# RMS-norm in the FFN half of an encoder block: 1/sqrt by bit trick and Newton steps on VectorE, two token tiles at a time

## The chip, the cores and the metric

The kernel runs on the 8 cores of one Trainium2 chip. Each core takes one batch element of 4096 tokens and works alone; nothing is exchanged. The time of an execution is that of its slowest core, in microseconds. A core has five instruction queues that run in order, each on its own engine: TensorE (PE, with its weight loads PEld), VectorE (DVE), ScalarE (ACT), GpSimd (POOL) and SyncE (SP, which only issues DMAs here). They meet through semaphores.

## The reference, cut to what matters

```python
def rms_norm(x, g):
    xf = x.astype(jnp.float32)
    y = xf * lax.rsqrt(jnp.mean(xf * xf, axis=-1, keepdims=True) + EPS)
    return (y * g.astype(jnp.float32)).astype(x.dtype)

def conv_ffn(h, w_up, w_dw, b_dw, w_down):
    u = causal_dwconv(h @ w_up, w_dw, b_dw)          # width 3
    val, gt = jnp.split(u, 2, axis=-1)
    return (jax.nn.gelu(gt) * val) @ w_down
...
    x = x + gt_m * rms_norm(token_mixer(...), g_post_mix[l])
    h = rms_norm(x, g_pre_ffn[l]) * (1.0 + sc_f) + sh_f
    y = conv_ffn(h, w_up[l], w_dw_ffn[l], b_dw_ffn[l], w_down[l])
    x = x + gt_f * rms_norm(y, g_post_ffn[l])
```

Per core the FFN half is 4096 x 1024 times 1024 x 5632, and 4096 x 2816 times 2816 x 1024.

## The kernel before, in words

The program has three stages, split by barriers. Stage 0 computes the modulation vectors. Stage 1 (token mixing) writes its result x1 to HBM. Stage 2 (the FFN, from about 2390 us to the end) is the one that the change touches. It walks over 16 tiles of 256 tokens (`mt`), and in each over 22 channel steps (`c`). A step is:

- `up_and_chain` (L826 to L862): 16 matmuls of 128x256 into one of three PSUM banks (4 to 6); ACT copies the two halves out (L841) and puts the two halo columns in front (L844); POOL saves the next halo (L846) and does the first tap of the width-3 convolution (L853); DVE does the other two (L856, L859). So a step has two of each of these.
- `gelu_prod` of the step before: one Gelu on ACT (L868), one product on DVE (L871).
- `down` (L880), four matmuls of 128x512 that accumulate in PSUM banks 0 to 3. They come four steps late, and those of the first seven steps of a tile all come at step 10, because banks 0 to 3 still hold the tile before.

At step 3 of the next tile comes `postnorm` for the tile that was finished: for each of its two halves of 128 tokens (`s`), ACT squares the 128x1024 result in PSUM and sums it (L890), DVE makes mean plus eps (L893), ACT takes the Sqrt (L897), DVE the reciprocal (L898), DVE scales the result (L899) and adds it to x1 (L902), and SP stores it. At step 8 `prenorm` does the same to the next tile's x1, up to the scaled copy x2n: L368, L371, L374, L375, L377. At step 13 `prenorm_b` transposes the two halves of x2n on PE (L385) and ACT (L390) and DVE (L396) take turns in copying them to h2T, one 128x128 block each.

The order on each engine is the order in which the Python program records the operations. A small recorder (`Sched`) adds a semaphore wait for every dependency, also for one between two instructions of the same engine, PE excepted:

```python
    def _need(self, e, key, val, waits):
        if key == e and e == "pe":
            return
```

Of the kernel before, what the change touches and what calls it, by code (L numbers as in the profile page):

```python
# [197 lines left out]
def _build_nc(NT=NT):  # L198
# [25 lines left out]
    with ExitStack() as es:  # L224
        S = Sched(nc, es)

        def ck(n):
# [18 lines left out]
        psum = es.enter_context(nc.psum_tensor("ps_all", [128, 4096], F32))
        bk = [Buf("bank%d" % i) for i in range(8)]
        bank = lambda i: psum[:, i * 512:(i + 1) * 512]
        V_QB8, V_HGLB, V_HGAB, V_WDWH, V_GLNH, V_BLNH = 0, 4, 8, 24, 148, 152
        A1, B1, A2, B2 = 0, 8, 16, 24  # L250
# [7 lines left out]
             reads=[b_onesf], writes=[b_onesf])  # L258
# [15 lines left out]
        with ExitStack() as s0:  # L274
# [512 lines left out]
        with ExitStack() as p2:  # L787
# [94 lines left out]
                            start=(c == 0), stop=(c == 21)), reads=[b_pr, b_wdn[c]], writes=[bk[bi]])  # L882

            def postnorm(mt, cur):
                for s in range(2):
                    j = 2 * mt + s
                    x1t, b_x1t = cur[s]
                    pm = psum[:, 2 * s * 512:(2 * s + 2) * 512]
                    ss, b_ss = small_rot.get()
                    S.op("act", lambda e, pm=pm, ss=ss: e.activation(out=junk[:], in_=pm, func=AF.Square, accum_out=ss),  # L890
                         reads=[bk[2 * s], bk[2 * s + 1]], writes=[b_junk, b_ss])
                    r1, b_r1 = small_rot.get()
                    S.op("dve", lambda e, ss=ss, r1=r1: e.tensor_scalar(out=r1, in0=ss, scalar1=1.0 / D, scalar2=EPS,  # L893
                                                                        op0=ALU.mult, op1=ALU.add),
                         reads=[b_ss], writes=[b_r1])
                    r2, b_r2 = small_rot.get()
# [17 lines left out]
            for mt in range(NT):  # L914
                h2T, b_h2 = tiles_h.pop(mt)
                for c in range(22):
                    up_and_chain(mt, c, h2T, b_h2)
                    if c >= 1:
                        gelu_prod(mt, c - 1)
                    elif mt >= 1:  # L920
                        gelu_prod(mt - 1, 21)
                    extra = max(0, D0 - c) if mt >= 1 else 0
                    pend.append((G + LAG + extra, seq, (lambda mt=mt, c=c: down(mt, c)))); seq += 1
                    if c == 21:
                        pend.append((G + LAG + extra, seq, (lambda mt=mt, cur=tiles_x[mt]: postnorm(mt, cur)))); seq += 1
                    ready = sorted([p_ for p_ in pend if p_[0] <= G], key=lambda p_: p_[1])
                    pend = [p_ for p_ in pend if p_[0] > G]
                    for p_ in ready:
                        p_[2]()
                    if c == 6 and mt + 1 < NT:  # L930
                        tiles_x[mt + 1] = [load_x1(2 * mt + 2), load_x1(2 * mt + 3)]
                    if c == 8 and mt + 1 < NT:
                        tiles_h[mt + 1] = h2_rot.get()
                        xas = [prenorm(x1_d, 2 * mt + 2 + s, tiles_x[mt + 1][s][0], tiles_x[mt + 1][s][1], xn_rot,
                                       tiles_h[mt + 1][0], tiles_h[mt + 1][1], s, A2, B2, split=True) for s in range(2)]
                    if c == 13 and mt + 1 < NT:
                        for s in range(2):
                            prenorm_b(xas[s][0], xas[s][1], tiles_h[mt + 1][0], tiles_h[mt + 1][1], s, A2, B2)
                    G += 1
# [77 lines left out]
```

How the kernel before makes its waits and increments, by code:

```python
        def run(e, eng):  # L132
            for rec in self.prog[e]:
                if rec[0] == "w":
                    key, val = rec[1], rec[2]
                    if isinstance(key, str):
                        eng.wait_ge(self.sem[key], rank[key][val])
                    else:
                        eng.wait_ge(self.dsem[key], val)
                elif rec[0] == "o":
                    ins = rec[1](eng)
                    if rec[2] in rank[e]:
                        ins.then_inc(self.sem[e], 1)
                else:
                    rec[1](eng).then_inc(self.dsem[rec[2]], 16)
```

## Time and profile before

| | us |
|---|---|
| time before, median of 2 runs | 3652.98 (3652.32 to 3653.64) |
| time of the profiled execution | 3655.35 |
| its span on the slowest core (core 3) | 3653.8 |
| spans of the eight cores | 3626.6 to 3653.8 |
| busy: PE / DVE / ACT / POOL | 2561.3 / 2302.9 / 1555.9 / 862.0 |

Busy time is summed over all stages. In stage 2 the slices of the page show DVE at seven tenths throughout, PE at six to eight, ACT at five, POOL at five to six, with the granted TensorE clock at 0.9 and more of its upper level (2.4 GHz). The mean granted clock over the whole span is 0.78 to 0.79 on all cores.

### The profile page before, as it was taken

The page shows a single profiled execution, that of the slowest core. Times are in us where ns is not written, and L with a number is a line of the kernel's source. Part 1 is how long each engine was busy: PE and PEld are TensorE (multiplying, and loading weights), DVE is VectorE, ACT ScalarE, POOL GpSimd, SP SyncE. Part 2 cuts the span into 40 slices and gives each one's busy share as a digit, 9 for nine tenths or more (in the row PEclk, how much of TensorE's full clock was granted, in tenths as well). Part 3 has the DMA queues.
Part 4 walks back from the last instruction along what each step waited for, and adds up shares of the span by engine and source line. Part 5 has one row for each costly group of instructions (what it writes and reads, how often), then busy time and mean ns, then how long its engine had stood idle before and what let it go on. Part 6 is the DMA issues. An engine that isn't in the chain of part 4 may idle for free.

```text
span 3653.8 us, 60280 instructions; the slowest of 8 cores (3626.6 to 3653.8 us)
## 1 busy us (share of the span) xinstructions
PE 2561.3 (70%) x17744; PEld 1723.2 (47%) x17744; DVE 2302.9 (63%) x5344; ACT 1555.9 (43%) x4005; POOL 862.0 (24%) x1585
## 2 busy tenths in 40 slices
PE   1146776876786786687677667177877887787787
PEld 1124544544454454454445444155555655555555
DVE  0277755665666665665666652077777777777777
ACT  0123433444344344434434333055555555555554
POOL 0100000000000000000000000265565665656565
PEclk8568857768767776876777777589998999999898
DMA  9830000000000000000000100921000000100000
GB/s 163 165 57 35 7 30 35 22 14 35 35 1 35 35 1 35 36 14 22 36 32 5 35 24 18 176 43 47 24 24 25 24 25 24 47 24 24 24 25 24
DMA packets 45798, 138.05 MB, mean 38 GB/s; under 512 B 4128, under 2 KB 4256, under 8 KB 45344
## 3 DMA queue, kind: packets, MB, share of 16 engines
q0 software_dynamic: 20272, 43.52, 7.6%
q1 hardware_dynamic: 25200, 90.67, 7.0%
q8 instruction: 145, 2.38, 0.3%
q14 instruction: 181, 1.48, 0.1%
HBM read 142.57 MB, written 35.13 MB: 49 GB/s over the span
## 4 chain that ended last, share of the span: by engine, by line
PE 44%; DVE 15%; ACT 13%; issue 12%; DMA 8%; POOL 5%; DVEq 1%; ACTq 1%; SPq 0%; POOLq 0%
PE ps_all L835 9%; PE ps_all L693 7%; PE ps_all L489 5%; PE ps_all L620 5%; PE ps_all L880 4%; POOL sb_g L853 4%; ACT sb_tg L708 3%; PE ps_all L630 2%; DMA sb_wa<-w_ada 2%; PE ps_all L519 2%; PE ps_all L740 2%; PE ps_all L656 2%; DMA sb_wup<-w_up 2%; DVE sb_g L856 2%; DVE sb_cacc L546 2%
## 5 line engine op out<-in xcount | busy, mean ns | idle before, releaser
L835 PE MATMUL ps_all<-sb_h2T,sb_wup 128*128 128x256 bf16 x5632 | 722.9, 287 | 104.7 <-ACT sb_us L841 80.4
L546 DVE SCALAR_TENSOR_TENSOR sb_cacc<-sb_u,sb_dv,sb_cacc 128x256 f32<-128x256 bf16 x1920 | 780.8, 478 | 0.0
L835 PEld LDWEIGHTS ps_all<-sb_h2T,sb_wup 128*128 128x128 bf16 x5632 | 574.9, 103 | 264.3 <-issue 126.5
L853 POOL TENSOR_SCALAR sb_g<-sb_us,sb_colv 128x256 f32<-128x256 f32 x704 | 569.1, 808 | 0.5 <-ACT sb_us L844 0.2
L592 POOL TENSOR_TENSOR sb_cacc<-sb_cacc,sb_stA 128x256 f32<-128x256 f32 x32 | 28.0, 876 | 1755.8 <-DVE sb_stA L585 1755.8
L859 DVE SCALAR_TENSOR_TENSOR sb_g<-sb_us,sb_colv,sb_g 128x256 f32<-128x256 f32 x704 | 371.0, 527 | 76.5 <-DVE sb_g L856 4.1
L856 DVE SCALAR_TENSOR_TENSOR sb_g<-sb_us,sb_colv,sb_g 128x256 f32<-128x256 f32 x704 | 336.9, 479 | 128.7 <-POOL sb_g L853 126.5
L880 PE MATMUL ps_all<-sb_wdn,sb_pr 128*128 128x512 bf16 x1408 | 352.5, 384 | 76.6 <-DVE sb_pr L871 76.6
L846 POOL COPY sb_halo<-sb_us 128x2 f32<-128x2 f32 x704 | 217.2, 309 | 497.6 <-ACT sb_us L844 493.9
L841 ACT ACTIVATE sb_us<-ps_all 128x256 f32<-128x256 f32 x704 | 262.9, 373 | 108.8 <-PE ps_all L835 100.0
L693 PE MATMUL ps_all<-sb_hT,sb_win 128*128 128x256 bf16 x2048 | 265.4, 287 | 37.3 <-ACT sb_tg L708 36.6
L693 PEld LDWEIGHTS ps_all<-sb_hT,sb_win 128*128 128x128 bf16 x2048 | 205.4, 103 | 93.1 <-issue 58.5
L620 PE MATMUL ps_all<-sb_QT,sb_KT 64*128 64x128 bf16 x1200 | 241.4, 277 | 0.0
L868 ACT ACTIVATE sb_g<-sb_g 128x256 f32<-128x256 f32 x352 | 146.7, 417 | 212.5 <-DVE sb_g L859 211.8
L880 PEld LDWEIGHTS ps_all<-sb_wdn,sb_pr 128*128 128x128 bf16 x1408 | 136.9, 99 | 198.9 <-issue 90.3
L740 PE MATMUL ps_all<-sb_wmo,sb_yT 128*128 128x512 bf16 x512 | 154.3, 469 | 102.3 <-DVE sb_xres L757 100.0
L708 ACT ACTIVATE sb_tg<-ps_all,sb_dv 128x256 f32<-128x256 f32 x256 | 121.7, 476 | 241.7 <-PE ps_all L693 206.4
L489 PE MATMUL ps_all<-sb_hT,sb_win 128*128 128x256 bf16 x1024 | 213.8, 380 | 11.8 <-ACT sb_tg L708 11.6
L519 PE MATMUL ps_all<-sb_hT,sb_win 128*128 128x256 bf16 x1024 | 140.2, 303 | 95.5 <-DVE sb_hT L396 51.9
L642 ACT ACTIVATE sb_PT<-ps_all,sb_constb 128x384 bf16<-128x384 f32 (+2 forms) x240 | 136.4, 568 | 104.3 <-PE ps_all L633 103.1
L871 DVE TENSOR_TENSOR sb_pr<-sb_g 128x256 bf16<-128x256 f32 x352 | 179.7, 510 | 0.4 <-ACT sb_g L868 0.3
L385 PE MATMUL ps_all<-sb_identb,sb_xn 128*128 128x128 bf16 x256 | 27.8, 275 | 207.6 <-DVE sb_xn L377 205.7
(139 smaller groups left out, 3541.9 us busy)
## 6 DMA issues: line engine op xcount, KB each, us to landing
sb_xin<-x SPq DMA_DIRECT2D x32, 512.0 KB, 5.1
sb_xres<-x SPq DMA_DIRECT2D x32, 512.0 KB, 3.4
x1s<-sb_xres SPq DMA_DIRECT2D x32, 512.0 KB, 2.7
sb_x2in<-x1s SPq DMA_DIRECT2D x32, 512.0 KB, 3.9
out<-sb_x2in SPq DMA_DIRECT2D x32, 512.0 KB, 2.7
sb_wa<-w_ada POOLq DMA_DIRECT2D x6, 2048.0 KB, 22.7
sb_wup<-w_up POOLq DMA_DIRECT2D x32, 352.0 KB, 24.6
sb_win<-w_in POOLq DMA_DIRECT2D x3, 2048.0 KB, 58.2
```

What stands on the lines that cost most here:

```text
L489: S.op("pe", lambda e, pb=pb, oc=oc, dc=dc: e.matmul(pb[:, 0:T], lhsT=win[:, dc, oc * 128:(oc + 1) * 128], rhs=hT[:, dc, :], start=(dc == ...
L546: S.op(eng, lambda e, cc=cc, k=k, wcol=wcol: e.scalar_tensor_tensor(out=cacc[:, cc, :], in0=u[:, cc, k:k + T], scalar=wcol, in1=cacc[:, cc ...
L620: S.op("pe", lambda e, so=so, i=i, po=po, hp=hp, rs=rs, ro=ro, s=s: e.matmul(psum[:, so + i * 128:so + (i + 1) * 128], lhsT=KT[po:po + 64, ...
L693: S.op("pe", lambda e, pg=pg, fc=fc, dc=dc, half=half, base=base: e.matmul(pg[:, half * T:(half + 1) * T], lhsT=win[:, dc, base + fc * 128 ...
L708: S.op("act", lambda e, pg=pg, tg=tg, half=half, fc=fc: e.activation(out=tg[:, half, :], in_=pg[:, half * T:(half + 1) * T], func=AF.Tanh, ...
L740: S.op("pe", lambda e, pm=pm, half=half, dc=dc, s=s: e.matmul(pm[:, half * 512:(half + 1) * 512], lhsT=yT[:, dc, s * 128:(s + 1) * 128], r ...
L835: S.op("pe", lambda e, pu=pu, half=half, cch=cch, dc=dc, h2T=h2T: e.matmul(pu[:, half * T:(half + 1) * T], lhsT=wup[:, dc, cch * 128:(cch ...
L841: S.op("act", lambda e, pu=pu, half=half, us=us: e.activation(out=us[:, 2:T + 2], in_=pu[:, half * T:(half + 1) * T], func=AF.Identity), r ...
L853: S.op("pool", lambda e, us=us, a=a, w0=w0, bc=bc: e.tensor_scalar(out=a[:], in0=us[:, 0:T], scalar1=w0, scalar2=bc, op0=ALU.mult, op1=ALU ...
L856: S.op("dve", lambda e, us=us, a=a, w1=w1: e.scalar_tensor_tensor(out=a[:], in0=us[:, 1:T + 1], scalar=w1, in1=a[:], op0=ALU.mult, op1=ALU ...
L859: S.op("dve", lambda e, us=us, a=a, w2=w2: e.scalar_tensor_tensor(out=a[:], in0=us[:, 2:T + 2], scalar=w2, in1=a[:], op0=ALU.mult, op1=ALU ...
L880: S.op("pe", lambda e, bi=bi, s=s, half=half, pr=pr, c=c: e.matmul(bank(bi), lhsT=pr[:, s * 128:(s + 1) * 128], rhs=wdn[:, c, half * 512:( ...
```

## The change

In stage 2 the Sqrt on ACT and the reciprocal on DVE go away. `rstd_from` takes both halves of a tile at once: two squares on ACT that write the two columns of a 128x2 buffer, then on DVE one mean-plus-eps and `rsqrt_dve`, which makes a first guess with a shift and a subtraction on the bits of the number and improves it with three Newton rounds of four operations. `postnorm` calls it once per tile and then scales and adds the two halves; at step 8 it is called once for the next tile and `scale_xn` scales the two halves. Only the very first tile's prenorm still goes the old way, and stage 1 is as it was.

```diff
+        def rsqrt_dve(v, b_v, n):
...
+            S.op("dve", lambda e: e.tensor_scalar(out=ti, in0=v.bitcast(I32), scalar1=1, scalar2=None,
+                                                  op0=ALU.arith_shift_right), reads=[b_v], writes=[b_ti])
+            S.op("dve", lambda e: e.tensor_scalar(out=y.bitcast(I32), in0=ti, scalar1=-1, scalar2=0x5f3759df,
+                                                  op0=ALU.mult, op1=ALU.add), reads=[b_ti], writes=[b_y])
+            for _ in range(3):
+                S.op("dve", lambda e: e.tensor_tensor(out=t, in0=y, in1=y, op=ALU.mult), reads=[b_y], writes=[b_t])
+                S.op("dve", lambda e: e.tensor_tensor(out=t, in0=t, in1=v, op=ALU.mult), reads=[b_t, b_v], writes=[b_t])
+                S.op("dve", lambda e: e.tensor_scalar(out=t, in0=t, scalar1=-0.5, scalar2=1.5, op0=ALU.mult, op1=ALU.add),
+                     reads=[b_t], writes=[b_t])
+                S.op("dve", lambda e: e.tensor_tensor(out=y, in0=y, in1=t, op=ALU.mult), reads=[b_y, b_t], writes=[b_y])
+            return y, b_y
+        def rstd_from(srcs, eps):
...
+            for s_, (ap_, bufs_) in enumerate(srcs):
+                S.op("act", lambda e, ap_=ap_, s_=s_, ssp=ssp: e.activation(out=junk[:], in_=ap_, func=AF.Square,
+                                                                           accum_out=ssp[:, s_:s_ + 1]),
...
             def postnorm(mt, cur):
+                pms = [psum[:, 2 * s * 512:(2 * s + 2) * 512] for s in range(2)]
+                rq, b_rq = rstd_from([(pms[s], [bk[2 * s], bk[2 * s + 1]]) for s in range(2)], EPS)
...
-                    S.op("act", lambda e, r1=r1, r2=r2: e.activation(out=r2, in_=r1, func=AF.Sqrt), reads=[b_r1], writes=[b_r2])
-                    S.op("dve", lambda e, r2=r2: e.reciprocal(out=r2, in_=r2), reads=[b_r2], writes=[b_r2])
...
-                        xas = [prenorm(x1_d, 2 * mt + 2 + s, tiles_x[mt + 1][s][0], tiles_x[mt + 1][s][1], xn_rot,
-                                       tiles_h[mt + 1][0], tiles_h[mt + 1][1], s, A2, B2, split=True) for s in range(2)]
+                        tx_ = tiles_x[mt + 1]
+                        rq, b_rq = rstd_from([(tx_[0][0][:], [tx_[0][1]]), (tx_[1][0][:], [tx_[1][1]])], EPS)
+                        xas = [scale_xn(tx_[s][0], tx_[s][1], xn_rot, rq[:, s:s + 1], b_rq) for s in range(2)]
```

How the instructions stand on two engines at a postnorm in the middle of stage 2. On DVE before, between the last product of the step (L871) and the next step's first tap (L856):

```order
L871 TENSOR_TENSOR sb_pr<-sb_g 128x256
L893 TENSOR_SCALAR sb_small<-sb_small 128x1
L898 RECIPROCAL sb_small<-sb_small 128x1
L899 SCALAR_TENSOR_TENSOR ps_all<-ps_all,sb_small,sb_GF 128x1024
L902 TENSOR_TENSOR sb_x2in<-ps_all,sb_x2in 128x1024
L893 TENSOR_SCALAR sb_small<-sb_small 128x1
L898 RECIPROCAL sb_small<-sb_small 128x1
L899 SCALAR_TENSOR_TENSOR ps_all<-ps_all,sb_small,sb_GF 128x1024
L902 TENSOR_TENSOR sb_x2in<-ps_all,sb_x2in 128x1024
L856 SCALAR_TENSOR_TENSOR sb_g<-sb_us,sb_colv,sb_g 128x256
```

On DVE now, from the product (L914 in the changed file) through the first Newton round:

```order
L914 TENSOR_TENSOR sb_pr<-sb_g 128x256
L398 TENSOR_SCALAR sb_rs_f<-sb_rs_f 128x2
L377 TENSOR_SCALAR sb_rs_i<-sb_rs_f 128x2
L379 TENSOR_SCALAR sb_rs_f<-sb_rs_i 128x2
L382 TENSOR_TENSOR sb_rs_f<-sb_rs_f 128x2
L383 TENSOR_TENSOR sb_rs_f<-sb_rs_f 128x2
L384 TENSOR_SCALAR sb_rs_f<-sb_rs_f 128x2
L386 TENSOR_TENSOR sb_rs_f<-sb_rs_f 128x2
```

The last four come two times more, then the two scalings and the two additions stand as before, L934 and L937. The two pairs of small operations have become one row of fifteen, each of which needs the one ahead of it; at the prenorm the same fifteen stand ahead of the two scalings to x2n (L404). In all 31 such rows replace 31 times four small operations.

On ACT before, at the same postnorm:

```order
L868 ACTIVATE sb_g<-sb_g 128x256
L890 ACTIVATE sb_junk,sb_small<-ps_all 128x1024
L897 ACTIVATE sb_small<-sb_small 128x1
L890 ACTIVATE sb_junk,sb_small<-ps_all 128x1024
L897 ACTIVATE sb_small<-sb_small 128x1
L841 ACTIVATE sb_us<-ps_all 128x256
L844 ACTIVATE sb_us<-sb_halo 128x2
```

And now:

```order
L911 ACTIVATE sb_g<-sb_g 128x256
L393 ACTIVATE sb_junk,sb_rs_f<-ps_all 128x1024 x2
L884 ACTIVATE sb_us<-ps_all 128x256
L887 ACTIVATE sb_us<-sb_halo 128x2
L884 ACTIVATE sb_us<-ps_all 128x256
```

The two squares stand together, and behind them ACT goes straight on to the next step's copies from PSUM; nothing on ACT waits for DVE between them any more.

## Rows read from the trace of the kernel before

**Rows 1.** Stretches of one tile of stage 2: busy time by engine (instructions), clock, DMA.
```profile
core 3: us, PE busy (x) PEld busy (x) DVE busy (x) ACT busy (x) POOL busy (x), PEclk, DMA share, GB/s
3101.18:3109.15 7.97, 2.93 (x19) 2.02 (x18) 5.48 (x9) 5.38 (x12) 1.38 (x4) 0.77 0.16 66
3109.15:3121.53 12.38, 12.13 (x78) 8.09 (x76) 11.34 (x27) 6.67 (x23) 9.33 (x16) 0.87 0.37 130
...
3126.65:3139.92 13.27, 5.38 (x43) 3.52 (x40) 11.49 (x25) 6.87 (x23) 9.43 (x18) 0.99 0.00 1
3139.92:3149.65 9.73, 6.23 (x44) 4.86 (x45) 2.75 (x10) 4.48 (x12) 0.82 (x4) 0.66 0.01 2
3149.65:3180.84 31.19, 31.19 (x246) 23.74 (x244) 28.34 (x61) 17.29 (x57) 25.10 (x46) 1.00 0.01 1
```

**Rows 2.** Timeline of DVE at that postnorm: start, length, instruction, idle before and releaser.
```profile
3101.18 0.14 DVE L893 TENSOR_SCALAR sb_small<-sb_small 128x1 f32<-128x1 f32 x1
3103.00 0.16 DVE L898 RECIPROCAL sb_small<-sb_small 128x1 f32<-128x1 f32 x1 [1.68 <-ACT sb_small L897]
3103.27 1.29 DVE L899 SCALAR_TENSOR_TENSOR ps_all<-ps_all,sb_small,sb_GF 128x1024 f32<-128x1024 f32 x1
...
3105.81 0.14 DVE L893 TENSOR_SCALAR sb_small<-sb_small 128x1 f32<-128x1 f32 x1
...
3109.15 0.48 DVE L856 SCALAR_TENSOR_TENSOR sb_g<-sb_us,sb_colv,sb_g 128x256 f32<-128x256 f32 x1
```

**Rows 3.** Timeline of ACT at the same postnorm.
```profile
3098.82 1.01 ACT L890 ACTIVATE sb_junk<-ps_all 128x1024 bf16<-128x1024 f32 x1
3099.72 0.19 ACT L890 ACTIVATION_READ_ACCUMULATOR sb_junk<-ps_all 128x1 f32 x1
3101.40 1.28 ACT L897 ACT_TABLE_LOAD   x1 [1.49 <-DVE sb_small L893]
...
3106.05 0.20 ACT L897 ACTIVATE sb_small<-sb_small 128x1 f32<-128x1 f32 x1 [2.14 <-DVE sb_small L893]
```

**Rows 4.** Timeline of PE in the same tile, the rows with long waits.
```profile
3107.29 7.87 PE L835 MATMUL ps_all<-sb_h2T,sb_wup 128*128 128x256 bf16 x48 [5.04 <-ACT sb_us L841]
...
3133.68 0.61 PE L385 MATMUL ps_all<-sb_identb,sb_x2n 128*128 128x128 bf16 x8
3143.42 1.01 PE L385 MATMUL ps_all<-sb_identb,sb_x2n 128*128 128x128 bf16 x8 [9.13 <-DVE sb_h2T L396]
```

**Rows 5.** Timeline of DVE at the prenorm of the same tile.
```profile
3121.53 0.15 DVE L371 TENSOR_SCALAR sb_small<-sb_small 128x1 f32<-128x1 f32 x1
...
3123.62 0.75 DVE L377 TENSOR_SCALAR sb_x2n<-sb_x2in,sb_small 128x1024 bf16<-128x1024 f32 x1
...
3126.65 0.48 DVE L856 SCALAR_TENSOR_TENSOR sb_g<-sb_us,sb_colv,sb_g 128x256 f32<-128x256 f32 x1 [0.68 <-POOL sb_g L853]
...
3129.60 0.49 DVE L856 SCALAR_TENSOR_TENSOR sb_g<-sb_us,sb_colv,sb_g 128x256 f32<-128x256 f32 x1 [0.53 <-POOL sb_g L853]
```

**Rows 6.** Groups by line, 2450 to 3654 us: count, busy, mean, idle before, releaser.
```profile
L868 ACT ACT_TABLE_LOAD x29 | 37.2, 1283 | 0.5
...
L897 ACT ACT_TABLE_LOAD x16 | 20.5, 1283 | 24.0 <-DVE sb_small L893 24.0
...
L898 DVE RECIPROCAL sb_small<-sb_small 128x1 f32<-128x1 f32 x32 | 5.2, 163 | 33.2 <-ACT sb_small L897 33.2
...
L375 DVE RECIPROCAL sb_small<-sb_small 128x1 f32<-128x1 f32 x28 | 4.6, 164 | 29.1 <-ACT sb_small L374 29.1
```

**Rows 7.** Timeline of DVE in stage 0, small operations, each waiting for the last.
```profile
100.06 0.17 DVE L342 COPY sb_modc<-sb_modT 128x8 f32<-128x8 f32 x1
100.34 0.17 DVE L343 SCALAR_TENSOR_TENSOR sb_modc<-sb_modT,sb_colv 128x8 f32<-128x8 f32 x1
```

**Rows 8.** Timeline of DVE: one tap without and one beside POOL work.
```profile
3109.73 0.48 DVE L859 SCALAR_TENSOR_TENSOR sb_g<-sb_us,sb_colv,sb_g 128x256 f32<-128x256 f32 x1
...
3115.76 0.59 DVE L859 SCALAR_TENSOR_TENSOR sb_g<-sb_us,sb_colv,sb_g 128x256 f32<-128x256 f32 x1
```

**Rows 9.** Timeline of POOL beside the second of these.
```profile
3115.35 0.73 POOL L853 TENSOR_SCALAR sb_g<-sb_us,sb_colv 128x256 f32<-128x256 f32 x1
```

More of the change, by code:

```diff
@@ L8 @@
 BF16 = mybir.dt.bfloat16
+I32 = mybir.dt.int32
 AF = mybir.ActivationFunctionType
@@ L364, in _build_nc @@
         tp_rot_i = [0]
+        rs_i = sb(es, "rs_i", [128, 16], I32)
+        rsi_rot = Rot([rs_i[:, 2 * i:2 * i + 2] for i in range(8)])
+        rs_f = sb(es, "rs_f", [128, 64], F32)
+        rsf_rot = Rot([rs_f[:, 2 * i:2 * i + 2] for i in range(32)])
+        def rsqrt_dve(v, b_v, n):
+            ti, b_ti = rsi_rot.get()
+            y, b_y = rsf_rot.get()
+            t, b_t = rsf_rot.get()
+            ti, y, t = ti[:, 0:n], y[:, 0:n], t[:, 0:n]
+            S.op("dve", lambda e: e.tensor_scalar(out=ti, in0=v.bitcast(I32), scalar1=1, scalar2=None,
[9 more added lines that the diff above has]
+            return y, b_y
@@ new lines, in rstd_from @@
+        def rstd_from(srcs, eps):
+            n = len(srcs)
+            ssp, b_ssp = rsf_rot.get()
+            for s_, (ap_, bufs_) in enumerate(srcs):
+                S.op("act", lambda e, ap_=ap_, s_=s_, ssp=ssp: e.activation(out=junk[:], in_=ap_, func=AF.Square,
+                                                                           accum_out=ssp[:, s_:s_ + 1]),
+                     reads=bufs_, writes=[b_junk, b_ssp])
+            rp, b_rp = rsf_rot.get()
+            rp = rp[:, 0:n]
+            S.op("dve", lambda e: e.tensor_scalar(out=rp, in0=ssp[:, 0:n], scalar1=1.0 / D, scalar2=eps,
+                                                  op0=ALU.mult, op1=ALU.add), reads=[b_ssp], writes=[b_rp])
+            return rsqrt_dve(rp, b_rp, n)
@@ L366, in prenorm, with scale_xn @@
+        def scale_xn(xin, b_xin, xn_rot, rcol, b_r):
+            xn, b_xn = xn_rot.get()
+            S.op("dve", lambda e, xn=xn, xin=xin, rcol=rcol: e.tensor_scalar(out=xn[:], in0=xin[:], scalar1=rcol,
+                                                                            scalar2=None, op0=ALU.mult),
+                 reads=[b_xin, b_r], writes=[b_xn])
+            return xn, b_xn
         def prenorm(src_d, j, xin, b_xin, xn_rot, hT, b_hT, s, Acol, Bcol, split=False):
@@ L887, in postnorm @@
                     x1t, b_x1t = cur[s]
[L888 to L896, printed above, removed]
-                    S.op("act", lambda e, r1=r1, r2=r2: e.activation(out=r2, in_=r1, func=AF.Sqrt), reads=[b_r1], writes=[b_r2])
-                    S.op("dve", lambda e, r2=r2: e.reciprocal(out=r2, in_=r2), reads=[b_r2], writes=[b_r2])
-                    S.op("dve", lambda e, pm=pm, r2=r2: e.scalar_tensor_tensor(
-                        out=pm, in0=pm, scalar=r2, in1=GF[:], op0=ALU.mult, op1=ALU.mult),
-                        reads=[bk[2 * s], bk[2 * s + 1], b_r2, b_GF], writes=[bk[2 * s], bk[2 * s + 1]])
+                    pm = pms[s]
+                    S.op("dve", lambda e, pm=pm, rq=rq, s=s: e.scalar_tensor_tensor(
+                        out=pm, in0=pm, scalar=rq[:, s:s + 1], in1=GF[:], op0=ALU.mult, op1=ALU.mult),
+                        reads=[bk[2 * s], bk[2 * s + 1], b_rq, b_GF], writes=[bk[2 * s], bk[2 * s + 1]])
                     S.op("dve", lambda e, pm=pm, x1t=x1t: e.tensor_tensor(out=x1t[:], in0=pm, in1=x1t[:], op=ALU.add),
```

## The prediction, made before the changed kernel was run

> **What bounds the kernel now.** I read the spans of the cores first: all eight lie close together, so one core stands for all. Then the stretches of one tile of stage 2, then the timelines of DVE, ACT and PE inside it. The tile shown runs from one postnorm to the next, 3101.18 to 3180.84 us, 79.66 us, and falls in two parts with different bounds [rows 1]. In its last 31.19 us PE is busy for 31.19: there PE is the bound. In the first 48.5 us PE waits: 5.04 us for a copy on ACT, and 9.13 us for the copies to h2T on DVE, whose transposes it had reached at 3133.68 while DVE came to them at 3139.92 [rows 1, 4]. So from the postnorm to the end of those copies DVE sets the pace, and PE is six microseconds ahead of it. What DVE loses or saves there moves the start of the PE-bound part one for one.
>
> The change edits two places, both in the DVE-bound part. **The postnorm** takes DVE 7.97 us, from 3101.18 to 3109.15 [rows 2]. Of these the two big operations take 3105.81 less 3103.27 = 2.54 us per half, 5.08 for both. The other 2.89 us are small operations and two waits for ACT's Sqrt. The first wait is 1.68 us, since a table load of 1.28 stands ahead of the Sqrt [rows 2, 3]; the second is shorter. Over sixteen postnorms the waits come to 33.2 us, over fourteen prenorms to 29.1, so 2.08 us a time in both [rows 6]: the tile shown is typical. **The prenorm** runs from 3121.53 to 3126.65, 5.12 us with 0.68 of waiting for POOL at its end, and costs 0.53 more at 3129.60, where POOL is again late because ACT was held up: 5.65 us [rows 5].
>
> **The change part by part.** What goes: the Sqrts, their waits, their table loads, the reciprocals. Thus 2.89 us of the postnorm and, of the prenorm's 5.65, all but the two scalings to x2n, 0.75 each [rows 5]: 5.65 less 1.50 = 4.15.
>
> What comes, per place: fifteen small operations on DVE in one dependent row. Call the time from one start to the next p. No row shows a 128x2 operation on integers or in such a row. The nearest are three: a reciprocal of 128x1, behind which the dependent operation starts 0.27 later [rows 2]; dependent 128x8 operations of stage 0, 0.28 apart, of which 0.17 is the operation and the rest the wait for the one ahead [rows 7]. If nothing but the operation's own length counted, p would be 0.14, the length of L893 [rows 2]. From the other side, a tap beside a POOL operation took 0.59 instead of 0.48, 0.11 more [rows 8, 9]; on every one of the fifteen that makes 0.28 + 0.11 = 0.39. I take 0.275, since those rows have the same recorder and the same kind of dependency; the row is then 4.1 us.
>
> Does the row start in time? It needs the second square. The first begins at 3098.82 and has its sum at 3099.91 [rows 3]. A second right behind it is through at about 3101.0 to 3101.1, an estimate from twice that distance; DVE comes at 3101.18. So the second square is hidden, by a hair. At the prenorm I count it as hidden too. Only at the very last postnorm, where nothing else is left, does DVE wait for it, 1.1 us.
>
> The sum, with sixteen postnorms and fifteen prenorms:
> - postnorms: 16 x (15 p - 2.89) + 1.1 = 16 x 1.235 + 1.1 = 20.9 us
> - prenorms: 15 x (15 p - 4.15) = 15 x (-0.025) = -0.4 us
> - together 465 p - 107.4 = **20.5 us more**.
>
> The sign changes at p = 0.231. At 0.14 the sum is -42, at 0.39 it is +74.
>
> What ACT gains lies beside this path. It is free some 5 us earlier at a postnorm: now it stands 2.14 us waiting for the second L893 [rows 3]. It will copy for two more steps, POOL will run two steps ahead, and PE loses its 5.04 us stop at once. But ACT's next Gelu needs DVE's taps, which stand behind the postnorm on DVE, so PE's stop comes back a few microseconds later with the same end. Its cover is the six microseconds by which PE is ahead at the transposes; if PE needed them, through a lower clock after the longer stop (the granted clock is 0.77 and 0.87 in the two stretches from the postnorm on, 1.00 in the PE-bound part [rows 1]), each tile would lose what goes beyond. I cost it at nothing. The two loads per tile ahead of a Gelu I also cost at nothing beyond the 0.68 and 0.53 above.
>
> POOL's operations now fall beside the small ones, eight at each place. They are the same operations as before, only earlier, so I add nothing in the sum. The Trainium skill ("SBUF — State Buffer", section "SBUF: two separate sides") says that DVE in a two-port mode or with two SBUF inputs and GpSimd share one port pair, and that the one who comes second is blocked for the whole instruction of the other. The rows above show a delay of 0.11 beside a POOL operation of 0.73, which is less than that, but for a long operation that may have met only the end of POOL's; no run here shows it for short ones. It is the third rival.
>
> **Against which time.** The sum goes on the profiled execution, 3655.35 (its span 3653.8 and 1.5 around it): 3675.9. That execution lies 2.4 above the median of the runs, 3652.98, so I say **3673**.
>
> **The rivals.**
> - *A cheap row.* The small operations follow each other with little or no gap, p between 0.14 and 0.23. For it: the two stalls on ACT really go. Against: both kinds of dependent rows show the gap. At p = 0.16 the sum is -33: 3620. Chance 0.16, spread over 3610 to 3650.
> - *The loads' whole price comes back.* Per tile four loads of 1.283 us go, two ahead of a Sqrt and two ahead of a Gelu; 62 of them over the stage are 79.5 us: 3573. For it: PE waits for ACT at every postnorm, 5.04 us [rows 4]. Against: the loads ahead of a Sqrt are already in the waits above, and behind those ahead of a Gelu DVE has work. Chance 0.04. The Trainium skill ("ScalarE: Activation LUTs", section "Rules for kernel authors") asks to group functions by table set and to budget about 2.7 us for a switch; the rows have 1.283.
> - *POOL blocks the row (slower).* Each of the four POOL multiplies that fall into a row holds one small operation for its whole length, 0.73 us [rows 9]. That is 2.9 us per row and 31 rows, 90 us: 3763. It decides from p = 0.39 on average, where the sum passes 2%. For it: DVE's taps do grow beside POOL. Against: they grow by 0.11. In part I give it 0.15, spread over 3700 to 3765, half of it beyond 2%.
> - *The loads stay.* If Square needed another table than Gelu, ACT would still load. Against: the first square follows a Gelu with no load between [rows 3]. DVE's path would be the same, 3673. Chance 0.03.
> - My forecast, 3650 to 3700, has 0.62.
>
> **Range and chances.** 3635 to 3710 leaves out half of the cheap rows (0.08), the loads' whole price (0.04) and half of the blocked rows (0.08). Two per cent, about what a measurement of this kernel can tell from no change, is 73 us: 3580 to 3726. Faster than that has only the second rival, 0.04; slower half of the third, 0.07; the rest, 0.89, is between.
>
> **What would show it.** In the changed profile: no table loads and no Sqrt in stage 2 behind the first tile; two squares back to back on ACT; fifteen small DVE operations 0.27 to 0.28 apart; 9.2 us from the first of them to the next tap at a postnorm instead of 7.97, and 5.6 at a prenorm with no wait for POOL behind it; PE's stop at the postnorm later but not gone; the last 31 us of a tile unchanged. It is wrong if the small operations stand closer or further apart than 0.25 to 0.30, if PE reaches the transposes after DVE, or if the PE-bound part changes its length.

## The result, and the profile after

The changed kernel takes 1.0094 times as long as the kernel before on the same chip, 95% interval 1.0062 to 1.0125. On 3652.98 us that is 34 us more (23 to 46), about 3687 us, where 20.5 more and 3673 were forecast. (Disturbed executions are left out of all ratios here, which leaves two of the kernel before on this chip.) The profiled execution of the changed kernel took 3690.84 us, 35.5 more than that of the kernel before.

Here are the stretches of one tile of the changed kernel, from one postnorm to the next: start and end, length, then the busy time of each engine, PE's granted clock, DMA share and GB/s. They answer to [rows 1].

```profile
core 0: us, PE busy (x) PEld busy (x) DVE busy (x) ACT busy (x) POOL busy (x), PEclk, DMA share, GB/s
3118.26:3127.94 9.68, 4.75 (x44) 4.01 (x41) 7.80 (x20) 2.07 (x9) 2.75 (x8) 0.88 0.14 55
3127.94:3140.10 12.16, 8.56 (x45) 5.64 (x47) 11.11 (x26) 6.58 (x20) 6.72 (x12) 0.67 0.37 130
3140.10:3146.33 6.23, 6.23 (x40) 3.81 (x39) 4.41 (x17) 2.35 (x11) 2.75 (x8) 1.00 0.01 3
3146.33:3158.77 12.44, 5.23 (x44) 3.79 (x42) 11.03 (x26) 4.87 (x17) 6.92 (x12) 0.91 0.00 1
3158.77:3168.76 9.99, 6.40 (x40) 4.82 (x42) 2.75 (x9) 4.47 (x12) 0.81 (x3) 0.61 0.01 2
3168.76:3200.20 31.44, 31.28 (x245) 23.97 (x246) 28.04 (x61) 18.57 (x60) 24.48 (x46) 1.00 0.00 1
```

The postnorm (first row) grew from 7.97 to 9.68 us and the prenorm (third) from 5.12 to 6.23. The five steps behind the prenorm shrank from 13.27 to 12.44: DVE no longer waits there for POOL. The PE-bound part is 31.44 us, and was 31.19. Means over the fourteen full tiles, taken from DVE's timeline, follow; "row" is the time from the first small operation to the first scaling, and a prenorm is counted with DVE's wait ahead of it:

| us per tile | row | postnorm | 5 steps | prenorm | 5 steps | h2T copies | PE-bound part | tile |
|---|---|---|---|---|---|---|---|---|
| before | 2.10 | 7.98 | 12.35 | 5.13 | 12.78 | 9.81 | 31.67 | 79.72 |
| changed | 4.62 | 9.71 | 12.26 | 6.16 | 12.22 | 9.81 | 31.69 | 81.86 |

So a postnorm costs 1.73 more, sixteen of them 27.7 us; a prenorm with the steps behind it 1.03 - 0.56 = 0.47 more, fifteen of them 7.0. That is the result. The table has the slowest core of each profile. Over all eight cores the tile went from 79.31 to 81.91 us, and the PE-bound part grew a little too, from 31.50 to 31.71.

DVE's timeline at that postnorm (start, length, instruction, idle before and releaser) answers to [rows 2]:

```profile
3118.26 0.16 DVE L398 TENSOR_SCALAR sb_rs_f<-sb_rs_f 128x2 f32<-128x2 f32 x1
3118.53 0.17 DVE L377 TENSOR_SCALAR sb_rs_i<-sb_rs_f 128x2 int32<-128x2 int32 x1
...
3119.07 0.16 DVE L382 TENSOR_TENSOR sb_rs_f<-sb_rs_f 128x2 f32<-128x2 f32 x1
3119.34 0.26 DVE L383 TENSOR_TENSOR sb_rs_f<-sb_rs_f 128x2 f32<-128x2 f32 x1
3119.80 0.17 DVE L384 TENSOR_SCALAR sb_rs_f<-sb_rs_f 128x2 f32<-128x2 f32 x1 [0.20 <-DVE sb_rs_f L383]
...
3120.63 0.41 DVE L383 TENSOR_TENSOR sb_rs_f<-sb_rs_f 128x2 f32<-128x2 f32 x1
...
3121.44 0.27 DVE L386 TENSOR_TENSOR sb_rs_f<-sb_rs_f 128x2 f32<-128x2 f32 x1
...
3122.87 1.29 DVE L934 SCALAR_TENSOR_TENSOR ps_all<-ps_all,sb_rs_f,sb_GF 128x1024 f32<-128x1024 f32 x1
```

The operations that run undisturbed start 0.27 us apart, about as forecast (0.275). But three of the fifteen last 0.26, 0.41 and 0.27 us instead of 0.16, and so the row takes 4.61 us, 0.307 each, where 15 x 0.275 = 4.1 were counted. POOL's timeline of the same microseconds, which answers to [rows 9], shows what they meet:

```profile
3119.04 0.55 POOL L896 TENSOR_SCALAR sb_g<-sb_us,sb_colv 128x256 f32<-128x256 f32 x1
...
3120.48 0.56 POOL L896 TENSOR_SCALAR sb_g<-sb_us,sb_colv 128x256 f32<-128x256 f32 x1
...
3121.14 0.55 POOL L896 TENSOR_SCALAR sb_g<-sb_us,sb_colv 128x256 f32<-128x256 f32 x1
```

The DVE operation of 3119.34 ends at 3119.60, and the POOL multiply at 3119.59. The next pair ends at 3121.04 and 3121.04, the third at 3121.71 and 3121.69. Over the rows of the trace (30 of the 31 have POOL's work beside them), 109 small operations of the form TENSOR_TENSOR begin 0.14 to 0.38 us after the start of a POOL multiply, and all of them end within 0.035 us of the multiply's end. Those that begin in its first 0.08 us, like L382 at 3119.07, aren't held: none of these 86 small operations lasts over 0.20 us.

At the prenorm there is one thing more, in the first of these rows of DVE's timeline, which answer to [rows 5]:

```profile
3140.35 0.17 DVE L398 TENSOR_SCALAR sb_rs_f<-sb_rs_f 128x2 f32<-128x2 f32 x1 [0.25 <-ACT sb_junk L393]
...
3145.00 1.42 DVE L404 TENSOR_SCALAR sb_x2n<-sb_x2in,sb_rs_f 128x1024 bf16<-128x1024 f32 x2
3146.33 0.48 DVE L899 SCALAR_TENSOR_TENSOR sb_g<-sb_us,sb_colv,sb_g 128x256 f32<-128x256 f32 x1
```

DVE waits 0.25 us for the second square. The tap behind the scalings waits for nothing.

PE's waits of stage 2 (who for whom, us in all, times, longest):

```profile
PE ps_all L878 <- ACT sb_us L884: 127.3, 15, 9.0
PE ps_all L428 <- DVE sb_h2T L439: 127.0, 14, 9.5
```

At each postnorm PE now stops once for 8.5 us instead of 5.0 and some shorter waits [rows 4]. At the transposes it waits for DVE as long as before: 9.1 us a tile.

### The profile page after: what moved, and what is told of

Same layout as the page of the kernel before. It is cut to its first block, busy times and chain, and to the rows that moved or that the text cites. A ratio compares the mean times of both kernels' runs of the same rounds, so it can differ in the third digit from the quotient of the medians.

```text
span 3689.3 us, 60652 instructions; the slowest of 8 cores (3667.3 to 3689.3 us)
## 1 busy us (share of the span) xinstructions
PE 2530.2 (69%) x17620; PEld 1725.1 (47%) x17744; DVE 2371.6 (64%) x5685; ACT 1461.1 (40%) x3882; POOL 831.9 (23%) x1585
## 4 chain that ended last, share of the span: by engine, by line
PE 42%; DVE 19%; issue 13%; ACT 12%; DMA 8%; POOL 4%; DVEq 1%; ACTq 0%; SPq 0%; POOLq 0%
PE ps_all L878 9%; PE ps_all L736 7%; PE ps_all L532 5%; PE ps_all L663 4%; PE ps_all L923 4%; ACT sb_tg L751 3%; DVE sb_g L899 3%; POOL sb_g L896 2%; PE ps_all L673 2%; DMA sb_wa<-w_ada 2%; PE ps_all L562 2%; DVE sb_cacc L589 2%; DMA sb_xin<-x 2%; PE ps_all L783 2%; DMA sb_wup<-w_up 2%
## 5 line engine op out<-in xcount | busy, mean ns | idle before, releaser
L896 POOL TENSOR_SCALAR sb_g<-sb_us,sb_colv 128x256 f32<-128x256 f32 x704 | 547.3, 777 | 0.8 <-ACT sb_us L887 0.5
L923 PE MATMUL ps_all<-sb_wdn,sb_pr 128*128 128x512 bf16 x1311 | 327.8, 381 | 81.0 <-ACT sb_us L887 48.7
L889 POOL COPY sb_halo<-sb_us 128x2 f32<-128x2 f32 x704 | 208.8, 297 | 560.9 <-ACT sb_us L887 548.8
L911 ACT ACTIVATE sb_g<-sb_g 128x256 f32<-128x256 f32 x352 | 145.7, 414 | 410.6 <-DVE sb_g L902 410.4
L914 DVE TENSOR_TENSOR sb_pr<-sb_g 128x256 bf16<-128x256 f32 x352 | 180.5, 513 | 0.4 <-ACT sb_g L911 0.3
L428 PE MATMUL ps_all<-sb_identb,sb_xn 128*128 128x128 bf16 x256 | 28.4, 279 | 213.2 <-DVE sb_xn L420 211.0
```

Of the source, the lines that this page charges most:

```text
L896: S.op("pool", lambda e, us=us, a=a, w0=w0, bc=bc: e.tensor_scalar(out=a[:], in0=us[:, 0:T], scalar1=w0, scalar2=bc, op0=ALU.mult, op1=ALU ...
L923: S.op("pe", lambda e, bi=bi, s=s, half=half, pr=pr, c=c: e.matmul(bank(bi), lhsT=pr[:, s * 128:(s + 1) * 128], rhs=wdn[:, c, half * 512:( ...
```

## The experiments

Nine further kernels ran, and both kernels once more, on three chips: the first four share one, the next four another, the last three a third. Each ratio is to the kernel before on the same chip, with its 95% interval.

**One Newton step less: is the row on the path?** The third refinement of 1/sqrt is left out, and the row has eleven operations.

```
-            for _ in range(3):
+            for _ in range(2):
```

> Two Newton rounds instead of three (the third refinement of 1/sqrt is left out): 4 small operations fewer in each of the 31 rows. Theory A (DVE sets the pace from the postnorm to the copies to h2T, and the row costs what its 15 operations take on DVE, 4.6 us with POOL beside them): the row falls to 3.3 to 3.6 us, 1.1 to 1.3 us less, 31 times, 34 to 40 us; ratio to the kernel before 0.998 to 1.000. Rival B (the row is hidden and the 34 us came from somewhere else, such as the clock or the second square): ratio stays at 1.009.

Measured: 1.0021 [0.9993, 1.0048]. The row takes 3.56 us, 1.06 less; a tile 79.82. 31 rows x 1.06 are 33 us, and 1.0094 less 1.0021 is 27 (1.0118, of the changed kernel's second measurement below, would make it 35). So the row stands on the path with its full length. With 31 x 3.56 the forecast's own sum gives 3 us more than before; 1.0021 is 8, with 3 inside the interval. The ratio lies a little above the expected 0.998 to 1.000.

**POOL's first operation waits for the row's end: what stretches the row?**

```
+            pool_gate.append(b_y)
...
                     S.op("pool", lambda e, us=us, cch=cch: e.tensor_copy(...),
-                         reads=[b_us], writes=[b_halo[cch]])
+                         reads=[b_us] + pool_gate, writes=[b_halo[cch]])
```

> The changed kernel with one more dependency: the first POOL operation behind each row of small operations waits for the row's end, so that no POOL operation runs beside the row. Theory A (the row costs 15 x 0.27 = 4.05 us, and POOL beside it adds 0.57): row 4.05 to 4.1 us in both places, 31 x 0.55 = 17 us less than the changed kernel, ratio to the kernel before 1.004 to 1.006, a little more if POOL's lateness makes DVE wait behind the prenorm. Rival C (an operation with two inputs from a 128x2 buffer takes longer whatever POOL does): row stays at 4.6 us, ratio 1.009.

Measured: 1.0115 [1.0065, 1.0165]. The groups by line of this kernel (count, busy, mean in ns, idle before), then the same two of the changed kernel:

```profile
L384 DVE TENSOR_TENSOR sb_rs_f<-sb_rs_f 128x2 f32<-128x2 f32 x90 | 14.5, 162 | 9.6 <-DVE sb_rs_f L383 0.3
L387 DVE TENSOR_TENSOR sb_rs_f<-sb_rs_f 128x2 f32<-128x2 f32 x90 | 14.5, 161 | 10.1 <-DVE sb_rs_f L385 1.0
```

```profile
L383 DVE TENSOR_TENSOR sb_rs_f<-sb_rs_f 128x2 f32<-128x2 f32 x90 | 23.1, 257 | 9.4
L386 DVE TENSOR_TENSOR sb_rs_f<-sb_rs_f 128x2 f32<-128x2 f32 x90 | 19.2, 214 | 10.1 <-DVE sb_rs_f L384 1.0
```

(Line 384 here is line 383 there, and 387 is 386.) With POOL kept away, 257 and 214 ns become 162 and 161, the row takes 4.08 us and the postnorm 9.17 instead of 9.71. POOL is what stretched it. The whole kernel gained nothing all the same, where 17 us were expected. At the prenorm POOL's operations now fall beside the scalings; DVE's and then POOL's timeline of this kernel:

```profile
3136.29 1.42 DVE L407 TENSOR_SCALAR sb_x2n<-sb_x2in,sb_rs_f 128x1024 bf16<-128x1024 f32 x2
3138.24 0.49 DVE L903 SCALAR_TENSOR_TENSOR sb_g<-sb_us,sb_colv,sb_g 128x256 f32<-128x256 f32 x1 [0.53 <-POOL sb_g L900]
```

```profile
3136.38 0.71 POOL L892 COPY sb_halo<-sb_us 128x2 f32<-128x2 f32 x1 [6.02 <-DVE sb_rs_f L387]
3137.07 1.07 POOL L900 TENSOR_SCALAR sb_g<-sb_us,sb_colv 128x256 f32<-128x256 f32 x1
```

The copy takes 0.71 us instead of 0.18 and the multiply 1.07 instead of 0.55, and DVE waits 0.53 for them: the prenorm is 6.32, no shorter. Part of the rest went into the PE-bound part, 32.06 us (changed kernel on the next chip: 31.76). What POOL costs is thus known for a row, 0.54 us, but that the kernel is faster without it was not shown this way.

**The postnorm alone** has the new rstd; the prenorm is as before.

```
-                        rq, b_rq = rstd_from([...], EPS)
-                        xas = [scale_xn(...) for s in range(2)]
+                        xas = [prenorm(x1_d, 2 * mt + 2 + s, ..., split=True) for s in range(2)]
```

> The change at the postnorm alone; the prenorm as in the kernel before. Theory A: the postnorm stays at 9.7 us (1.73 us more than before, 15 times, and some 3 us at the end), the prenorm returns to 5.1 us and 0.5 us of waiting for POOL behind it: 28 to 30 us more than before, ratio 1.008. Rival D (the two places share a cost, for instance a PE that runs out of its lead only when both are longer): ratio clearly below 1.005.

Measured: 1.0090 [1.0063, 1.0118]. Postnorm 9.78, prenorm 5.14, tile 81.59. Most of the loss is the postnorm's, as in the table.

**The batch kept, the bit trick taken back:** one Sqrt on ACT and one reciprocal on DVE for both halves.

```
-            return rsqrt_dve(rp, b_rp, n)
+            S.op("act", lambda e: e.activation(out=rq, in_=rp, func=AF.Sqrt), reads=[b_rp], writes=[b_rq])
+            S.op("dve", lambda e: e.reciprocal(out=rq, in_=rq), reads=[b_rq], writes=[b_rq])
+            return rq, b_rq
```

> The batching alone, without the bit trick: two squares back to back, one 128x2 mean, one Sqrt on ACT for both halves, one reciprocal on DVE. Theory A: from the mean to the scaling DVE loses 2.1 us (0.27, the wait of 1.68 for table load and Sqrt less what is hidden, 0.27), once per place: postnorm 7.2 us instead of 7.97, prenorm 3.5 to 3.9 us instead of 5.12 with the wait for POOL behind it somewhat larger or gone. 16 x 0.8 and 15 x 1.4 to 1.9 make 34 to 41 us less than before, ratio 0.989 to 0.991. Rival E (the table loads themselves are what costs, wherever they stand): half of the loads ahead of a Sqrt are merged already before, so nothing changes, ratio 1.000.

Measured: 0.9948 [0.9916, 0.9980], faster than both kernels, and the lowest ratio of all that ran, though two of the later intervals overlap it. DVE's timeline at a postnorm:

```profile
3155.30 0.16 DVE L398 TENSOR_SCALAR sb_rs_f<-sb_rs_f 128x2 f32<-128x2 f32 x1
3157.14 0.17 DVE L403 RECIPROCAL sb_rs_f<-sb_rs_f 128x2 f32<-128x2 f32 x1 [1.68 <-ACT sb_rs_f L402]
3157.41 1.29 DVE L938 SCALAR_TENSOR_TENSOR ps_all<-ps_all,sb_rs_f,sb_GF 128x1024 f32<-128x1024 f32 x1
```

From the first small operation to the scaling 2.11 us pass, table load and wait included: less than half of the fifteen operations' 4.62. The postnorm takes 7.21, as expected; the prenorm 4.31, more than the 3.5 to 3.9 expected, with 12.29 behind it; the tile is 77.82. The expected ratio, 0.989 to 0.991, was lower. Besides the prenorm, the PE-bound part, 31.90 us, took back some 0.4 us per tile against the kernel before on the second chip (31.49).

**Both kernels again, on the second chip.** No edit.

> The kernel before, unchanged, for a profile on the same chip as the runs beside it. All theories: postnorm 7.97 us, prenorm 5.12, tile near 79.5 us; differences of the tile's time from the first profile can only lie in the PE-bound part or in the clock.

> The changed kernel, unchanged, once more and beside the others. Theory A: ratio to the kernel before 1.009 (34 us), postnorm 9.7 us, prenorm 6.2 us, rows of 4.6 us. If the ratio came out at 1.005 or below, the first one was chip noise and the forecast of 20 us was right as it stood.

Measured: the kernel before 3641.26 us in its one execution, tile 79.22; the changed kernel 1.0118 [1.0074, 1.0162], row 4.62, postnorm 9.71, prenorm 6.26, PE-bound part 31.76, tile 81.98. The chip changes nothing in the rows.

**The fifteen operations spread** one by one behind DVE's taps and products of the next three steps, the scalings after that, at both places. A call of drip() stands behind each tap and product on DVE.

```
+            def dv_(fn, reads, writes):
+                drip_q.append(lambda: S.op("dve", fn, reads=reads, writes=writes))
...
+                    drip()
...
-                        pend.append((G + LAG + extra, seq, (lambda mt=mt, cur=tiles_x[mt]: postnorm(mt, cur)))); seq += 1
+                        pend.append((G + LAG + extra, seq, (lambda mt=mt: post_a(mt)))); seq += 1
+                        pend.append((G + LAG + extra + 3, seq, (lambda mt=mt, cur=tiles_x[mt]: postnorm(mt, cur)))); seq += 1
```

> The same fifteen operations, but each put alone behind one of the DVE operations of the next three steps (at the postnorm steps 4 to 6, at the prenorm 9 to 11), the scalings behind them. Theory A1 (most of the 0.27 us of one is the wait for the one ahead, and it goes when other work stands between): an operation adds 0.05 to 0.16 us, a row 0.8 to 2.4 instead of 4.6, 31 x 2.2 to 3.8 = 70 to 118 us less than the changed kernel, ratio to the kernel before 0.977 to 0.990, unless PE becomes the bound on the way. Rival A2 (each operation takes a slot of 0.27 on DVE whatever stands around it): only the 0.57 beside POOL can change, ratio 1.004 to 1.010.

Measured: 1.0150 [1.0071, 1.0229], far from the 0.977 to 0.990 expected; the interval contains the changed kernel's 1.0118 on this chip, so it is not shown to be slower than that. The first part of the reason holds; DVE's timeline:

```profile
3036.04 0.47 DVE L907 SCALAR_TENSOR_TENSOR sb_g<-sb_us,sb_colv,sb_g 128x256 f32<-128x256 f32 x1
3036.43 0.15 DVE L392 TENSOR_SCALAR sb_rs_f<-sb_rs_f 128x2 f32<-128x2 f32 x1
3036.61 0.48 DVE L911 SCALAR_TENSOR_TENSOR sb_g<-sb_us,sb_colv,sb_g 128x256 f32<-128x256 f32 x1
3037.02 0.15 DVE L394 TENSOR_TENSOR sb_rs_f<-sb_rs_f 128x2 f32<-128x2 f32 x1
3037.09 0.48 DVE L907 SCALAR_TENSOR_TENSOR sb_g<-sb_us,sb_colv,sb_g 128x256 f32<-128x256 f32 x1
...
3047.04 0.48 DVE L911 SCALAR_TENSOR_TENSOR sb_g<-sb_us,sb_colv,sb_g 128x256 f32<-128x256 f32 x1
3047.44 0.48 DVE L907 SCALAR_TENSOR_TENSOR sb_g<-sb_us,sb_colv,sb_g 128x256 f32<-128x256 f32 x1
3048.02 0.48 DVE L911 SCALAR_TENSOR_TENSOR sb_g<-sb_us,sb_colv,sb_g 128x256 f32<-128x256 f32 x1
...
3057.75 0.48 DVE L907 SCALAR_TENSOR_TENSOR sb_g<-sb_us,sb_colv,sb_g 128x256 f32<-128x256 f32 x1 [6.61 <-POOL sb_g L904]
```

From tap L907 to L911, which needs its result, 0.57 us with a small operation between and 0.58 without: it costs nothing. From L911 to the next L907 it is 0.48 against 0.40: 0.08. But now DVE waits 6.61 us for POOL. PE's timeline and ACT's show two things that the deferral brought:

```profile
3044.16 0.59 PE L934 MATMUL ps_all<-sb_wdn,sb_pr 128*128 128x512 bf16 x2 [2.57 <-DVE sb_x2in L956]
3046.68 8.26 PE L934 MATMUL ps_all<-sb_wdn,sb_pr 128*128 128x512 bf16 x26 [1.94 <-DVE sb_x2in L956]
```

```profile
3052.77 1.06 ACT L401 ACTIVATE sb_junk<-sb_x2in 128x1024 bf16<-128x1024 f32 x1 [3.76 <-DMA sb_x2in<-x1s]
...
3055.03 1.06 ACT L401 ACTIVATE sb_junk<-sb_x2in 128x1024 bf16<-128x1024 f32 x1 [1.10 <-DMA sb_x2in<-x1s]
...
3056.08 0.37 ACT L892 ACTIVATE sb_us<-ps_all 128x256 f32<-128x256 f32 x1
```

The first is on PE: the postnorm reads PSUM banks 0 to 3, which the next tile's down products need, and PE waits 4.6 us a tile for them. That is not what DVE waits for: the four copies that ACT makes from 3056.08 on are of ups that PE had finished before those downs. The second is on ACT, and it is: the load of the next tile's x1 stands behind the store of the deferred postnorm in SP's queue, so ACT's squares of the prenorm wait for it (68.2 us over the stage, 27 times; the changed kernel has no such wait). The copies stand behind these squares on ACT, POOL's tap behind the copies, and DVE behind POOL.

**The Sqrt a step later, so that no engine waits for it:** squares and mean in one step (post_a), Sqrt in the next (post_b), reciprocal and scalings in the third; likewise at the prenorm.

```
+                        pend.append((G + LAG + extra, seq, (lambda mt=mt: post_a(mt)))); seq += 1
+                        pend.append((G + LAG + extra + 1, seq, (lambda mt=mt: post_b(mt)))); seq += 1
+                        pend.append((G + LAG + extra + 2, seq, (lambda mt=mt, cur=tiles_x[mt]: postnorm(mt, cur)))); seq += 1
```

> Both halves together as in the change, but Sqrt on ACT one step after the squares, reciprocal and scaling on DVE another step later (postnorm at steps 3, 4 and 5, prenorm at 8, 9 and 10), so that DVE waits for nothing. Theory A: DVE spends 0.27 + 0.27 for the mean and the reciprocal and then the scalings: postnorm 5.6 us instead of 7.97, prenorm 2.0 instead of 5.12 and 0.53 behind it; 16 x 2.35 and 15 x 3.65 are 92 us less than before, ratio 0.975; PE's lead at the transposes (6 us) may run out and give back a part, then 0.975 to 0.985. Rival F (the four table switches per tile, which stay, stop DVE wherever they stand, 1.28 us each): half of it is lost, ratio 0.988 or above.

Measured: 0.9954 [0.9918, 0.9989], less gain than expected and none over the pair of Sqrts; it lies where rival F had put it (0.988 or above). DVE's waits:

```profile
DVE sb_g L907 <- POOL sb_g L904: 86.8, 98, 1.3
...
DVE sb_rs_f L398 <- ACT sb_junk L393: 33.7, 16, 4.6
```

The waits for the Sqrt are gone, but those for POOL doubled (42.7 in the kernel before on that chip), and the second square is waited for 2.1 us a time, 2.92 at one prenorm. Here too ACT's squares wait for the load of x1, 31.2 us in all. The two rows together are some 74 us more waiting than in the kernel before, of the 92 us that were to be gained; 0.9954 is 17.

**Only the prenorm's row spread**, where no bank hangs on it; the edit is that of the spread kernel without the "+ 3".

> The fifteen operations of the prenorm alone put singly behind DVE operations of steps 9 to 11; the postnorm's row in one piece at step 3 as in the change, so that PSUM banks 0 to 3 come free as early as there. Theory A1 with a bound on PE (a spread operation adds about 0.08 us; the kernel that spread both lost because its postnorm freed the banks three steps later and PE stood for them): the prenorm's row costs 1.2 us instead of 4.6, 15 x 3.5 = 52 us less than the changed kernel, ratio to the kernel before 0.994 to 0.999. Rival A2 (the small operations cost their slots wherever they stand): ratio 1.008 to 1.012. Rival A3 (any scaling that comes later than in the change starves DVE, bank or not): ratio 1.005 or above.

Measured: 1.0036 [1.0003, 1.0070], 0.006 to 0.008 below the changed kernel: 21 to 30 us, half of what was expected; the interval does not exclude rival A3. (The expectation takes the banks as what cost the other spread kernel its gain; by the traces above it was the load of x1.) The tile is 80.20. DVE's waits for POOL grew from 31.5 us in the changed kernel to 56.5, which is about the half that is missing. One of them, in DVE's timeline, then in ACT's, and PE's at the transposes:

```profile
3036.73 0.48 DVE L907 SCALAR_TENSOR_TENSOR sb_g<-sb_us,sb_colv,sb_g 128x256 f32<-128x256 f32 x1 [1.73 <-POOL sb_g L904]
```

```profile
3033.99 1.06 ACT L401 ACTIVATE sb_junk<-sb_x2in 128x1024 bf16<-128x1024 f32 x1
...
3035.05 0.37 ACT L892 ACTIVATE sb_us<-ps_all 128x256 f32<-128x256 f32 x1
```

```profile
3046.47 0.61 PE L436 MATMUL ps_all<-sb_identb,sb_x2n 128*128 128x128 bf16 x8 [0.56 <-DVE sb_x2n L412]
```

ACT's two squares of the prenorm take it from 3032.77 to 3035.05. The next copies stand behind them, and POOL and DVE wait for these. In the changed kernel ACT and POOL lose the same time there, but DVE has its row to do meanwhile. At the transposes PE now waits for x2n: its lead of six microseconds is used up there.

**ACT does mean, eps and Sqrt in one instruction behind its squares;** DVE does the reciprocal and the scalings, one step later at both places (first kernel) or at the prenorm alone (second, with 0, 1 in the last line).

```
-            S.op("dve", lambda e: e.tensor_scalar(out=rp, in0=ssp[:, 0:n], scalar1=1.0 / D, scalar2=eps, ...
+            S.op("act", lambda e: e.activation(out=rp, in_=ssp[:, 0:n], func=AF.Sqrt, scale=1.0 / D, bias=epsc[:]), ...
...
+            POST_LATE, PRE_LATE = 1, 1
```

> No mean on DVE: ACT does two squares and at once one Sqrt with 1/D as its scale and eps as its bias, for both halves; DVE does one reciprocal and the scalings one step later (postnorm step 4, prenorm step 9), so that it waits for neither square nor Sqrt. Theory A: postnorm 5.35 us instead of 7.97, prenorm 1.7 instead of 5.12 and 0.53 behind it: at most 16 x 2.6 + 15 x 3.95 = 101 us less than before, ratio 0.972; PE, whose lead shrinks by one step at the bank release, gives back a part: 0.975 to 0.988. Rival F (the table switches stop DVE): 0.992 or above.

> As the one beside it, but the postnorm's reciprocal and scaling at step 3, right behind the Sqrt: DVE waits there 1.3 to 1.6 us for table load and Sqrt, postnorm 6.8 us, banks free earlier than in the one beside it. If the bank release is what limits (theory A with PE's lead), it is no slower than the one beside it although DVE waits: ratio 0.975 to 0.988. If DVE's own time decides, it is 16 x 1.4 = 22 us slower than the one beside it, 0.006 in the ratio.

Measured: 0.9993 [0.9967, 1.0019] and 0.9960 [0.9933, 0.9986]. DVE's timeline of the first:

```profile
3011.90 0.48 DVE L907 SCALAR_TENSOR_TENSOR sb_g<-sb_us,sb_colv,sb_g 128x256 f32<-128x256 f32 x1 [3.01 <-POOL sb_g L904]
...
3032.80 0.49 DVE L907 SCALAR_TENSOR_TENSOR sb_g<-sb_us,sb_colv,sb_g 128x256 f32<-128x256 f32 x1 [3.39 <-POOL sb_g L904]
```

ACT's timeline shows what is behind the first of these:

```profile
3008.73 1.28 ACT L401 ACT_TABLE_LOAD   x1
3010.02 0.30 ACT L401 ACTIVATE sb_rs_f<-sb_rs_f,sb_epsc 128x2 f32<-128x2 f32 x1
3010.23 0.37 ACT L892 ACTIVATE sb_us<-ps_all 128x256 f32<-128x256 f32 x1
```

The time no longer spent on rstd comes back as waits for POOL, 3.01 and 3.39 us. POOL waits for ACT's copies there, and these stand behind two squares, the table load and the Sqrt, 3.9 us from 3006.35 to 3010.23. So the table switches do hold DVE, by way of ACT and POOL: both ratios lie where rival F had put them (0.992 or above), and how much of the wait is the squares' and how much the load's no run separates. The second kernel, in which DVE waits for ACT's Sqrt at the postnorm (28.4 us in all), isn't slower. The bank release that its expectation names is not the reason, since PE waits for those banks in neither kernel; DVE's waits for POOL and for the Sqrt are 110.5 us in it and 120.5 in the first. Four versions that shorten what rstd takes on DVE end between 0.995 and 0.999. That suggests that from there on ACT's queue, and not DVE's own instructions, bounds these places.

## Why the prediction was right or wrong

**Right, by its own steps.** DVE sets the pace from the postnorm to the copies: what the rows added came out one for one (the kernel with one Newton step less, and the table). The table loads on ACT gave nothing back beyond the two waits: in the changed kernel no Sqrt and no load for one is left in these tiles, and it is slower. PE's stop came back later, 8.47 us that end 13.2 us after the postnorm's start, where 5.04 ended 6.1 after it, but PE's lead at the transposes held (3152.71 for PE, 3158.77 for DVE, 6.1 us; 6.2 before). Undisturbed small operations start 0.27 us apart. The second square was hidden at the postnorms. POOL's waits of 0.68 and 0.53 at the prenorm [rows 5] went: the five steps behind it take 0.56 less.

**The step that failed** is the price of the row: "They are the same operations as before, only earlier, so I add nothing in the sum." Measured, p is 4.62 / 15 = 0.308, not 0.275. The forecast's own sum with it is 465 x 0.308 - 107.4 = 35.8 us, and 34 were measured. That difference, 31 x (4.62 - 4.125) = 15 us, is all of the miss of 14. (The second measurement, 1.0118, is 43 us, 27 to 59; 35.8 lies inside both intervals.) The stretched operations account for it: the 109 small operations held by a POOL multiply last 0.301 us on average instead of 0.16, which over thirty rows is 0.51 us per row. That POOL stretches them was shown by keeping it away; that the kernel would be 15 us faster without it was not, since there POOL's operations met the scalings instead. By the forecast's own signs it is wrong in this: the mean distance, 0.308, is outside 0.25 to 0.30.

The rival in which POOL blocks the row was thus right in its mechanism and wrong in its price. It took the whole 0.73 us of each multiply, 2.9 per row. What counts is only what is left of the multiply when the DVE operation arrives, and since the operations of a row come 0.27 apart, that is 0.18 to 0.41 us, of which 0.16 would have been spent anyway. The reading of [rows 8, 9] was the mistake behind both: 0.11 was taken for what a DVE operation loses beside POOL, though the tap had begun 0.41 us into a multiply of 0.73 and so met only what was left of it; the prediction had named that possibility. The Trainium skill ("SBUF — State Buffer", section "SBUF: two separate sides") says that of a DVE operation with two SBUF inputs or in a two-port mode and a GpSimd operation the later is blocked until the other's whole instruction is through; the ends of the operations with two inputs agree with it, 109 within 0.035 us, except that an operation that begins in the first 0.08 us passes.

**A smaller miss:** "At the prenorm I count it as hidden too." DVE waits there for the second square in half of the tiles, 0.25 us each, less than 2 us together. At the last postnorm it waits 0.9 us more than before; 1.1 was counted.

**Open:** the forecast took the PE-bound part as unchanged. Over all eight cores it is 31.4 and 31.5 us per tile in the two profiles of the kernel before, 31.7 in the changed kernel (some 3 us over the stage) and 32.0 in the kernels in which POOL waits, the postnorm alone is changed, or a pair of halves shares a Sqrt, which takes back a part of each gain. That it changes its length was one of the forecast's signs of being wrong. The granted clock in that part is 1.00 in all of them. In the stretch of the h2T copies ahead of it, it is 0.62 to 0.63, 0.59, and 0.55 to 0.57, in the same order, so PE starts the PE-bound part with more left to do. That fits a slower clock around the copies as the cause; no run changes the clock alone. DVE's longest waits left are those for ACT at the h2T copies, 5.9 us a tile; letting the two engines' copies run without waiting for each other wasn't tried.

## What to carry to other kernels

A row of small operations, each needing the last, costs its number times the distance between two starts (here 0.27 us, for one to eight elements per partition), and a function of one instruction on a free engine can be cheaper even with a table load and a wait: 2.1 us against 4.6. The gain lay in batching two halves, not in moving the function to another engine. When work is moved beside another engine's, look at where each instruction would meet the other's and price the rest of that one; before work is deferred to fill a gap, ask what stands behind it in every queue, here the load of the next tile behind its store; and before work is taken off one engine, ask what that engine will then wait for, here ACT's squares and table loads in front of its copies.

## What the runs showed of the hardware that was not expected

- A 128x2 operation with two inputs on DVE that begins 0.14 us or more into a POOL multiply of 0.55 ends with it, up to 0.42 us long instead of 0.16; one that begins in its first 0.08 us is not held. It goes the other way too: beside a DVE scaling of 128x1024 a POOL copy of 0.18 us took 0.71.
- A 128x2 operation between two taps of which the second needs the first costs next to nothing where POOL does not hold it (0.57 against 0.58 us from start to start; medians 0.59 and 0.58), elsewhere 0.08; in a row of its own kind it costs 0.27.
